# Three constants' products instead of twelve ahead of tile 0's transposes, at the norm behind the dense stage

**Profiler page.** The page is one execution under the profiler, slowest core; times in us unless marked ns, Lnnn a source line. Parts: engine busy times, 40 slices in busy tenths (PEclk is TensorE's granted clock), DMA queues, the critical chain, the costliest instruction groups (busy, mean ns, idle before and its releaser), DMA issues.

```text
span 1510.0 us, 18872 instructions
## 1 busy us (share of the span) xinstructions
PE 1483.2 (98%) x7113; PEld 1229.0 (81%) x7113; DVE 1205.0 (80%) x1191; ACT 929.4 (62%) x777; POOL 22.7 (2%) x27
## 2 busy tenths in 40 slices
PE   9999999999999999999999999999999999999995
PEld 8868888888868888888878888888888888888884
DVE  4985644546885898998888899889899889889887
ACT  5443444334533477767767777777777777777773
POOL 1010000000010000000000000000000000000000
PEclk9999999999999999999999999999999999999998
DMA  9533555535333399999999999999999999999991
GB/s 340 182 122 107 196 188 182 190 117 195 112 110 142 138 350 369 368 358 374 338 342 372 367 358 370 373 328 350 367 369 361 369 345 338 381 369 360 374 365 67
DMA packets 171745, 430.47 MB, mean 285 GB/s; under 512 B 6752, under 2 KB 23264, under 8 KB 155392
## 3 DMA queue, kind: packets, MB, share of 16 engines
q1 hardware_dynamic: 170688, 423.29, 77.9%
q0 software_dynamic: 960, 5.86, 1.1%
HBM read 428.08 MB, written 1.05 MB: 284 GB/s over the span
## 4 chain that ended last, share of the span: by engine, by line
PE 93%; DVE 4%; issue 2%; ACT 0%; DMA 0%; SPq 0%; DVEq 0%; ACTq 0%
PE bank L561 25%; PE bank L563 25%; PE bank L562 25%; PE bank L548 4%; PE bank L857 2%; PE bank L517 2%; PE bank L596 1%; PE bank L597 1%; PE bank L949 1%; PE bank L598 1%; PE bank L962 1%; PE bank L721 1%; DVE work L1772 1%; DVE split L1377 1%; DMA ring<-w_in 0%
## 5 line engine op out<-in xcount | busy, mean ns | idle before, releaser
L1377 DVE TENSOR_TENSOR split<-ring,split 128x2048 fp32r<-128x2048 f32 (+1 forms) x397 | 900.5, 2274 | 210.3 <-ACT split L1081 209.9
L1081 ACT CAST split<-ring 128x2048 fp32r<-128x2048 f32 (+1 forms) x397 | 753.5, 1899 | 245.8 <-PE bank L563 236.2
L561 PE MATMUL bank<-split,xs 128*128 128x512 f32 (+3 forms) x1248 | 485.6, 389 | 7.9 <-DVE hs L1655 4.1
L563 PE MATMUL bank<-split,xs 128*128 128x512 f32 (+3 forms) x1248 | 478.0, 383 | 0.0
L562 PE MATMUL bank<-split,xs 128*128 128x512 f32 (+3 forms) x1248 | 477.2, 382 | 0.0
L561 PEld LDWEIGHTS bank<-split,xs 128*128 128x128 f32 x1248 | 235.8, 189 | 53.1 <-issue 6.8
L563 PEld LDWEIGHTS bank<-split,xs 128*128 128x128 f32 x1248 | 235.1, 188 | 44.8
L562 PEld LDWEIGHTS bank<-split,xs 128*128 128x128 f32 x1248 | 235.5, 189 | 41.6
L561 PE MATMUL bank<-split,hs 128*128 128x512 f32 x536 | 209.5, 391 | 0.0
L563 PE MATMUL bank<-split,hs 128*128 128x512 f32 x536 | 208.6, 389 | 0.0
L562 PE MATMUL bank<-split,hs 128*128 128x512 f32 x536 | 208.6, 389 | 0.0
(11 more groups left out here) (212 smaller groups left out, 916.1 us busy)
## 6 DMA issues: line engine op xcount, KB each, us to landing
ring<-moe_gate SPq DMA_DIRECT2D x112, 1024.0 KB, 7.0
ring<-moe_up SPq DMA_DIRECT2D x112, 1024.0 KB, 7.2
ring<-moe_down SPq DMA_DIRECT2D x112, 1024.0 KB, 6.9
ring<-w_in SPq DMA_DIRECT2D x16, 1024.0 KB, 9.0
ring<-ffn_gate SPq DMA_DIRECT2D x11, 1024.0 KB, 5.1
ring<-ffn_up SPq DMA_DIRECT2D x11, 1024.0 KB, 5.1
ring<-ffn_down SPq DMA_DIRECT2D x11, 1024.0 KB, 5.0
ring<-w_out SPq DMA_DIRECT2D x8, 1024.0 KB, 4.8
```

The lines of the kernel that those rows point to most:

```text
L561: mm(o, ah, hi[:, kk, cols], start=first and kk == 0, stop=False)
L563: r = mm(o, al, hi[:, kk, cols], start=False, stop=last and kk == k - 1)
L1081: copy(run.parts(i)[0], run.raw(i)[:, 0:k * n].rearrange("p (k n) -> p k n", k=k)).then_inc(hi_ok, 1)
L1377: tt(lo, run.raw(i)[:, 0:k * n].rearrange("p (k n) -> p k n", k=k), hi.bitcast(F32), ALU.subtract).then_inc(lo_ok, 1)
```

**Timings so far.**

- median of 3 runs: 1511.02 us (1510.69 to 1512.79)
- the profiled execution: 1511.83 us, span 1510.0 us
- mean granted TensorE clock: 0.995
- PE busy: 1483.2 us, 98% of the span
- PEld busy: 1229.0 us, 81%
- DVE busy: 1205.0 us, 80%
- ACT busy: 929.4 us, 62%
- chain that ended last, by engine: PE 93%, DVE 4%, issue 2%
- TensorE rows of `keep_clock` (L517): 164, median 379 ns each

**Computes.**

```python
for l in range(DEPTH):                      # DEPTH = 2
    proj = x @ w_in[l]                      # combined input projection
    ...                                     # mLSTM heads and sparse attention
    mix = concatenate([ml_out, at_out], -1) @ w_out[l]
    x = layer_norm(ALPHA * x + mix, ln1_g[l], ln1_b[l])
    if l % 2 == 0:
        ffn = swiglu(x, ffn_w_gate[j], ffn_w_up[j], ffn_w_down[j])   # dense stage
    else:
        ffn = moe_ffn(x, ...)               # top 2 of 8 experts
    x = layer_norm(ALPHA * x + ffn, ln2_g[l], ln2_b[l])
```

**Modification.** The number of constants' products ahead of the transposes is now looked up by stage and tile. Stage 1 is the norm behind layer 0's attention, stage 2 the norm behind the dense stage, stage 3 the norm behind layer 1's attention. The one number that differs is that of stage 2, tile 0: three in place of twelve.

```diff
                         if of_tile and t:
                             of_tile(0)
-                        keep_clock((12, 0 if of_tile else 4)[t], filler)
+                        keep_clock(((12, 4), (3, 4), (12, 0))[stage - 1][t], filler)
                         pe.wait_ge(x_ready, (stage - 1) * T + t + 1)
```

**After the run.** About level: a run takes 0.19% less time than it did.

With three products the kernel took 1509.36 us (median of 20 runs, 1507.0 to 1512.76) against 1512.10 us for the kernel before (median of 20). The ratio is 0.9981 with a 95% interval of 0.9975 to 0.9988, which is 1.8 to 3.8 us less. The interval excludes 1, so the gain is small but clear of the noise. The profiled execution took 1509.93 us, its span is 1508.1 us and its mean granted clock 0.993.

The account below looks back on a forecast made before the run. The prediction took the chain through the norm (VectorE rows, TensorE transposes, ScalarE casts, VectorE low parts, next layer's first products) as the bound: 1511.0 - 2.4 = 1508.6 us, range 1507.2 to 1511.2.

Parts of the forecast that it names:

- The twelve products last longer than the wait that they bridge, and the transposes gain about 3.6 us: Norm behind the dense stage, TensorE: with three products, tile 0's transposes start near 346.95 instead of 350.58 us, 3.6 us sooner.
- VectorE, at tile 1's statistics, passes on only 2.4 us of that: Same norm: VectorE, busy until 349.48 us, takes tile 0's low parts 2.4 us sooner than 351.91; 1.2 us ends as waiting.
- Everything behind shifts rigidly, nothing gives it back: Behind tile 0's low parts: tile 1's norm, transposes and first products all move 2.4 us sooner, with nothing later returning it.
- The new idle time, about 2.2 us, probably keeps the clock: TensorE between tile 0's transposes and the first products: idles about 2.2 us, a gap short enough that the clock probably holds.
- If the clock fell, it would cost 4.8 us: Clock at half after that gap: 4.8 us of first products, constants and tile 1's transposes takes twice as long, giving 1513.4 us.
- 1511.0 - 2.4 = 1508.6 us: Whole kernel: the time before, 1511.0 us, less the low parts' gain of 2.4 us, gives 1508.6 us, 0.16% faster.

**Why the prediction was right, and where a step of it missed.**

The measured outcome: 1512.10 us became 1509.36 us, 0.19% less (interval 0.12 to 0.25%). The main cause is that tile 0's transposes had been held up by TensorE's own constants, which ran 3.7 us past the moment at which tile 0's rows were ready. With nine of the twelve taken away, VectorE could take the low parts of tile 0 2.5 us sooner, counted from tile 0's last norm pass, and the first product behind them came 2.56 us sooner (4.63 us after that pass instead of 7.19).

- *The twelve products last longer than the wait that they bridge, and the transposes gain about 3.6 us.* Right: 3.72 us by start times, from 350.58 to 346.86 us.
- *VectorE, at tile 1's statistics, passes on only 2.4 us of that.* Right in mechanism. The low parts follow the end of tile 1's statistics directly, and their start moved by 2.55 us; the prediction let them wait for the end of the last short instruction before them (349.48 us), while in the trace they begin at 349.36. That this is the limit was shown by a kernel with six products: its transposes stood 1.1 us later than with three, and its low parts and first products stood no later.
- *Everything behind shifts rigidly, nothing gives it back.* Right where the clock held: in a second profile of the changed kernel the first gather of the expert stage, 160 us on, was 2.58 us sooner than before, counted from tile 0's last norm pass. With three or six products of constants ahead of the transposes, with three ahead and five behind, with none, or with five behind alone, the profiles without a fall of the clock all had the same 9.89 us from that pass to tile 1's first product (12.45 before). These kernels have four to twelve products fewer than the kernel before, so the gain isn't the time of the products removed.
- *The new idle time, about 2.2 us, probably keeps the clock.* This step missed. The idle time was 2.19 us, as forecast, but the granted clock fell to 0.50 (1.2 GHz) in one of the two profiles of the changed kernel and stayed at 1.00 (2.4 GHz) in the other. The forecast rested on the idle end of the kernel, where the clock was still 1.00 two us on; one execution that kept its clock doesn't show that all do. The trace of the kernel before held a counterexample, shown below the list. In the first profile after, even the 2.09 us of idle time near the kernel's end, which the kernel before has too, was followed by a fall.
- *If the clock fell, it would cost 4.8 us.* Mis-sized: it cost 1.00 us there. The clock fell only after most of tile 0's first products had run and came back before tile 1's transposes, so that 1.67 us were lost up to those transposes (5.47 us from tile 0's first product to them, against 3.80). Of these, 0.67 us came back, since VectorE's next weight split, for which TensorE otherwise waits, was done by then.
- *1511.0 - 2.4 = 1508.6 us.* The time came out 0.76 us above the forecast. The kernel before was 1512.10 us over 20 runs instead of 1511.02 over three, 1.08 us more, and the gain by the medians, 2.74 us, took 0.34 us of that back. That it came so near 2.4 is partly luck: the trace gives 2.56 us where the clock stays up and 1.56 us where it falls, and the interval of the gain is 1.8 to 3.8 us.

The counterexample stands in layer 0 of the kernel before. TensorE idled 2.36 us, longer than the new gap by 0.17 us, and behind it the clock was at 0.50 (0.78 in the window from 320 us, 0.87 in the one from 324):

```profile
321.25 0.58 PE L561 MATMUL bank<-split,xs 128*128 128x256 f32 x1 [2.36 <-DVE hs L1655]
322.00:324.00 2.00, 2.00 (x12) 2.00 (x11) 1.69 (x1) 0.28 (x1) 0.00 (x0) 0.50 0.03 8
```

The Trainium skill, in "TensorE: Matmul & The Clock Gate", section "Part 1: The HAM clock gate", says that the watch on TensorE's activity runs freely and isn't started anew by a kernel, so that the level can change at different places in different runs of one kernel. The traces agree that the level differs between runs: the same kernel with the same 2.19 us of idle time had a lowest window of 0.50 in one execution and of 1.00 in another. They don't show what decides it.

How often the clock falls at this norm with three products is open. One such fall is 2 x 0.33 + 2 x 0.50 + 2 x 0.02 = 1.70 us of full clock, or 0.0011 of the span. The mean granted clock with three was 0.9951 over the 20 runs of the result and 0.9948 over 11 more, beside which the kernel before had 0.9949 over 34 runs on the same chip. This speaks against a fall in every run. It doesn't settle the share, since the mean also holds falls elsewhere: the clock fell near 320 us, ahead of the change, in six of the eight profiles, and behind the idle time near the end in four. With no product at all the mean was 0.9928, the kernel took 1511.73 us, and one of its two profiles showed a fall and had lost 1.92 us: in such an execution the clock gives back most of what the earlier transposes bring.

**What to carry to other kernels.**

Work that only bridges a wait is sized by the wait: compare its end with the moment at which the awaited data is ready, and take away what overshoots. What an earlier start is worth is read one step further down, at the next engine's program order; here 3.7 us became 2.6. Three products, which end with the wait, and six, with which the transposes start 1.1 us later, gave the same start of the low parts. Filler, which is work done only to keep the clock up, may be missed in the next idle stretch when it is taken away ahead of one wait, and a single profile of the clock doesn't settle whether it is. Before the clock is taken as safe, look in the trace at hand for every gap of that size.

**What the runs showed of the hardware.**

The granted clock's answer to the same idle time differs between executions of one kernel. After 2.19 us of idle time it was 1.00 throughout in one profile of the changed kernel and 0.50 in another. Near the end of the kernel, 2.09 us of idle time stand ahead of eight matmuls in all eight profiles. The eight took 2.06 to 2.08 us in four of them and 2.51 to 3.33 us, with a fall, in the other four. Of the first kind is the kernel before, of the second the first profile after:

```profile
1493.32 2.08 PE L962 MATMUL bank<-er,selT 128*128 128x512 f32 x8 [2.09 <-DVE er L1795]
```
```profile
1491.24 3.33 PE L962 MATMUL bank<-er,selT 128*128 128x512 f32 x8 [2.09 <-DVE er L1795]
```

The 2.36 us of idle time in layer 0 were followed by a fall in six of the eight profiles, and the clock stayed at 1.00 in the second profile of the changed kernel and in the one with five products behind the transposes. From the first product behind that gap to tile 0's last norm pass it was 24.31 us in the kernel before, with the fall, and 22.89 us in the second profile of the changed kernel, without it. So a fall cost 1.42 us there, more than the 1.00 us at the norm.

The fall can also come late. In the first profile of the changed kernel TensorE was at work again from 350.15 us on. A matmul that began at 351.24 us still took 0.33 us, and one that began at 351.80 us took 0.51 us.
